# Moving two small sums of VectorE behind the first maxima of a local attention, and one projection into other PSUM banks

**Profiler page.** How to read it: one execution, slowest core, us unless ns; L and a number is a source line. 1 busy time by engine, 2 the same in 40 slices (tenths; PEclk the granted TensorE clock), 3 DMA queues, 4 the chain that set the end, 5 groups by cost and what they waited for, 6 DMA issues and landing times. The chain is left out here.

```text
span 1595.5 us, 21574 instructions
## 1 busy us (share of the span) xinstructions
PE 1540.3 (97%) x7420; PEld 929.9 (58%) x7420; DVE 671.3 (42%) x1897; ACT 592.8 (37%) x1592; POOL 539.7 (34%) x509
## 2 busy tenths in 40 slices
PE   7999999999899999999999999999999999999998
PEld 6665555555455555554444488567667667667443
DVE  3453445343554444453443301235345345444634
ACT  5232445353433333332221212356456456456111
POOL 0011335254533332333000100456556456546400
PEclk9999999999999999999999999999999999999999
DMA  8510310100111111134111903110010010100322
GB/s 260 130 66 3 74 24 1 24 1 1 27 28 27 27 28 27 53 109 143 53 53 43 240 27 83 37 28 15 1 41 15 2 41 15 28 15 2 132 79 79
DMA packets 110725, 82.98 MB, mean 52 GB/s; under 512 B 51424, under 2 KB 99808, under 8 KB 110208
## 3 DMA queue, kind: packets, MB, share of 16 engines
q1 hardware_dynamic: 107920, 71.82, 16.4%
q0 software_dynamic: 2384, 9.08, 2.0%
q10 hardware_dynamic: 288, 0.49, 0.1%
HBM read 68.27 MB, written 11.01 MB: 50 GB/s over the span
## 5 line engine op out<-in xcount | busy, mean ns | idle before, releaser
L1093 POOL TENSOR_SCALAR work_odd<-work_odd 128x64 f32<-128x64 f32 (+8 forms) x224 | 260.5, 1177 | 199.4 <-DVE work_odd L1165 167.4
L1093 POOL TENSOR_SCALAR work<-work 128x256 f32<-128x256 f32 (+7 forms) x160 | 197.8, 1239 | 337.6 <-DVE work L1162 337.2
L776 PE MATMUL PS<-hT,w_slots 128*128 128x512 f32 x544 | 258.8, 594 | 4.3 <-DVE queries L2505 1.8
L1144 DVE CUSTOM_DVE_ANT_0 PS<-PS,work_odd 128x64 f32<-128x64 f32 (+4 forms) x192 | 105.3, 558 | 186.4 <-PE PS L992 176.4
L1054 ACT ACTIVATE work<-PS 128x256 f32<-128x256 f32 (+3 forms) x192 | 80.5, 433 | 253.0 <-PE PS L1020 252.6
L1054 ACT ACTIVATE work_odd<-PS 128x384 f32<-128x384 f32 (+3 forms) x228 | 99.6, 462 | 175.1 <-PE PS L1020 174.2
L992 PE MATMUL PS<-keys,queries 128*128 128x512 f32 (+4 forms) x512 | 138.7, 394 | 0.0
L1063 ACT ACTIVATE work_odd<-PS,work_odd 128x64 f32<-128x64 f32 (+8 forms) x224 | 123.7, 557 | 29.7 <-DVE work_odd L1144 27.9
L776 PEld LDWEIGHTS PS<-hT,w_slots 128*128 128x128 f32 x544 | 92.7, 191 | 65.5 <-issue 64.6
L992 PEld LDWEIGHTS PS<-keys,queries 128*128 128x128 f32 x512 | 84.1, 190 | 51.3 <-issue 39.4
L1063 ACT ACTIVATE work<-PS,work 128x257 f32<-128x257 f32 (+9 forms) x160 | 91.9, 574 | 50.7 <-DVE work L1153 27.8
(11 more groups left out here) (344 smaller groups left out, 2326.1 us busy)
## 6 DMA issues: line engine op xcount, KB each, us to landing
w_slots<-w_mem_kv SPq DMA_DIRECT2D x16, 512.0 KB, 4.3
w_slots<-w_in_odd SPq DMA_DIRECT2D x13, 512.0 KB, 4.6
w_slots<-w_in_even SPq DMA_DIRECT2D x12, 512.0 KB, 4.4
work<-x SPq DMA_DIRECT2D x8, 512.0 KB, 8.8
w_slots<-w_in_even SPq DMA_DIRECT2D x16, 256.0 KB, 4.6
work<-w_out_even SPq DMA_DIRECT2D x8, 512.0 KB, 6.5
work_odd<-x SPq DMA_DIRECT2D x8, 512.0 KB, 4.3
x_scratch<-work_odd SPq DMA_DIRECT2D x8, 512.0 KB, 2.9
```

Source lines behind the costliest of these rows:

```text
L776: return nc.tensor.matmul(PS[:, bank, :], w[:, m, :], hT[:, m, cut], start=m == 0, stop=m == KT - 1)
L1093: ins = nc.gpsimd.tensor_scalar(cut, cut, coef[:, p["col"]:p["col"] + 1], None, ALU.mult)
L1144: ins = nc.vector.tensor_tensor_reduce(out=lg, in0=lg, in1=u["tr"]["bias"](p), scale=1.0, scalar=3e38, op0=ALU.add, op1=ALU.min, accum_out=mn)
```

**Starting point.**

| | before |
|---|---|
| median of 3 runs | 1596.56 us (1594.46 to 1596.62) |
| the profiled execution | 1597.32 us, span 1595.5 us |
| TensorE matmuls busy | 1540.3 us, 97% |
| VectorE busy | 671.3 us, 42% |
| ScalarE busy | 592.8 us, 37% |
| GpSimd busy | 539.7 us, 34% |
| mean granted clock of TensorE | 0.996 |

**Computes.**

```
def even_layer(h, mem_n, ...):
    (c_q, c_kv, k_rope, g_mla, q_swa, k_swa, v_swa, g_swa,
     q_mem, g_mem) = split_cols(h @ w_in, EVEN_SPLITS)
    o_mla = mla_attention(c_q, c_kv, k_rope, ...) * silu(g_mla)
    o_swa = banded_attention(q_swa, k_swa, v_swa, pos, table, SWA_WINDOW, sinks) * silu(g_swa)
    o_mem = memory_attention(q_mem, mem_n, w_mem_kv) * silu(g_mem)
    return concatenate([o_mla, o_swa, o_mem], axis=-1) @ w_out
```

**Patch.** The product of the local keys goes to banks 4 and 5 in place of 2 and 3, and no longer waits for VectorE's second turn of the queries. In the swa stage, VectorE's setup makes the sums `right_1` and `right_2` for two of the four blocks of `hT`, and the evacuation step of the first product (`p1`) makes the other two. The two sums of the weights that this step made before (`own[2]`, `own[3]`) are made in the step of the second product; the steps after it take their far and cross sums one step later, four of them in one step. The planner is given 2.8 us in place of 1.4 us for `p1`'s step, and the products wait for the steps that now make their operands.

```
-    def local_keys(pe, b):
-        pe.wait_ge(first_turned, 2)
-        return project("feat", wsl[:, 0], b, None)
-    even_jobs.append((cols(we, (0, E_KSWA, P)), local_keys, copy_out(flat2(swk))))
+    even_jobs.append((cols(we, (0, E_KSWA, P)), "feat", copy_out(flat2(swk))))
     first_job = len(even_jobs) - 6
-    even_banks = lambda n: {0: 0, 1: 2, 2: 4, 3: 6, 4: 0, 5: 2}.get(n - first_job, 2 * (n % 2))
+    even_banks = lambda n: {0: 0, 1: 2, 2: 4, 3: 6, 4: 0, 5: 4}.get(n - first_job, 2 * (n % 2))
...
+    def near_sums(js):
+        for j in js:
+            nc.vector.tensor_tensor(right_1[:, j, :], hT_12[:, j, :], hT_11[:, j, :], ALU.subtract)
+            nc.vector.drain()
+            nc.vector.tensor_tensor(right_2[:, j, :], hT_22[:, j, :], right_1[:, j, :], ALU.subtract).then_inc(right_made, 1)
+        return nc.vector.drain()
+
     def right_sums(dve):
-        for j in range(H):
-            nc.vector.tensor_tensor(right_1[:, j, :], hT_12[:, j, :], hT_11[:, j, :], ALU.subtract)
-            dve.drain()
-            nc.vector.tensor_tensor(right_2[:, j, :], hT_22[:, j, :], right_1[:, j, :], ALU.subtract).then_inc(right_made, 1)
-        dve.drain()
+        near_sums(range(H // 2))
...
         if at == 0:
-            after[0] += [far_sum(0), far_sum(1)]
-            after[1] += [far_sum(2), far_sum(3)]
-            after[2] += [cross_sum(0), cross_sum(1)]
+            own = block_sums(nc.vector, left_of(3, 1), left_sums)
+
+            def first_left():
+                nc.vector.wait_ge(left_made, 1)
+                own[2]()
+                return own[3]()
+            after[0] += [first_left]
+            after[1] += [far_sum(0), far_sum(1)]
+            after[2] += [far_sum(2), far_sum(3), cross_sum(0), cross_sum(1)]
             after[3] += [cross_sum(2), cross_sum(3)]
...
-            own = block_sums(nc.vector, left_of(3, 1), left_sums)
-
-            def rest_of_first(bank):
-                nc.vector.wait_ge(left_made, 1)
-                own[2]()
-                return own[3]()
-            p1["dve"], p1["dve_us"] = rest_of_first, 1.4
+            p1["dve"], p1["dve_us"] = lambda bank: near_sums(range(H // 2, H)), 2.8
             p6["made"] = (left_made,)
             p6["emit"] = first_cross
-            p3["sums"], p7["sums"], p4["sums"] = (base,), (base, base + 1, base + 2), (base + 3, base + 4)
+            p3["sums"], p7["sums"], p4["sums"] = (base + 1,), (base + 1, base + 2, base + 3), (base + 3, base + 4)
```

**Forecast.** TensorE, busy 97% of the span, was taken as the bound, so only its gaps count. Gains of 1.3 + 1.5 + 1.5 less 0.1 make 4.2 us, from 1596.6 to 1592.4 us, range 1590.0 to 1594.8.

**Effect.** New time over old: 0.9962, so close to no change.

The changed kernel takes 1590.10 us (median of 6 runs, 1588.94 to 1591.92) against 1596.52 us before (6 runs, 1594.46 to 1596.62). The ratio is 0.9962, with a 95% interval of 0.9950 to 0.9973, so it is faster by 0.27 to 0.50%. The profiled execution took 1590.83 us, with a span of 1589.0 us.

What follows compares the result with a forecast made beforehand.

Steps and rivals of the forecast that it cites:

- Local keys, forecast 1.3 us: Ahead of the local keys' product: the 2.03 us wait ends with ScalarE's copy, start near 141.25 not 142.56, gaining 1.3 us.
- The first maxima move 1.5 us earlier, as two sums of the weights go behind them: Start of local attention: only two rest sums move behind the first maxima; with the drain about 1.5 us earlier.
- The gap is left at about 3.4 us, as the products stay where they are: Ahead of local attention's scores that reuse the first scores' bank: the 4.96 us gap shrinks to about 3.4 us.
- that products move into the gap: Local attention's gap, side case: if products move into it, the kernel takes about 1591 us.
- A gap of 3.4 us probably doesn't bring the clock down: Behind local attention's gap: TensorE's clock, 0.50 to about 434.3 before, probably stays up; if it falls, 1593.9 us.
- Without the clock's fall, 1.5 us are gained: Behind local attention's gap: the 1.2 GHz level costs some 1.7 us, of which 1.5 us is counted as gain.
- Given back: 0.1 us: Local attention: two more cross sums, about 1.5 us, ahead of the maximum at 445.65 cost 0 to 0.5 us, say 0.1.

**Why the prediction held, and where its steps missed.**

The forecast was 1592.4 us (1590.0 to 1594.8); 1590.1 us was measured, 0.1 us inside the range and 2.3 us faster than the likeliest case. That it is inside is in part luck: two steps of the sum failed, and up to 2.6 us came from places that it left out. The change touches two places: the product of the local keys, which waited for VectorE to free its banks, and the start of local attention, where TensorE stood still for 4.96 us.

**The main cause of the 6.4 us is that TensorE spends less time at its lower clock level.** Over the timed runs, (1 - mean granted clock) x span fell from 9.6 and 9.2 us (two sets of 21 runs before) to 5.0 us (6 runs after), some 4.4 us less. Of this, the part at the start of local attention (1.4 to 2.7 us) is shown by an experiment; where the rest comes from is open in part. The figure also counts low level while TensorE stands still, so it is rather too high. Waits and order bring the rest: 1.36 us ahead of the local keys' product, and about 1 us at the start of local attention; with these it makes 6.8 us, where 6.4 us were measured. The first pair of traces alone doesn't show it: there the figure falls by 1.8 us only (7.2 to 5.4 us), and 1.3 us of their 6.5 us are two waits for transfers of output weights, which varied from 0 to 1.4 us between traces of the kernel before.

*Local keys, forecast 1.3 us.* Right: the wait shrank from 2.03 to 0.67 us, and it ended with ScalarE's copy, as forecast.

*The first maxima move 1.5 us earlier, as two sums of the weights go behind them.* Right: the third scores, the first that wait for an exponential, came 12.51 us behind the stage's first matmul before and 11.06 us after, and it was these two sums that moved, while all sums of hT stayed ahead of the maxima.

*The gap is left at about 3.4 us, as the products stay where they are.* Missed; that products move into the gap had been named only as a side case, at about 1591 us. With the first product's VectorE step costed at 2.8 us in place of 1.4 us, the planner put one 512-column matmul into the gap, which became 2.02 and 0.39 us. With this number alone set back to 1.4, the matmul went behind the scores, the gap was 3.52 us, and the kernel took 1591.76 us, 1.7 us more than the changed one (in the traces, local attention took 1.56 us more).

*A gap of 3.4 us probably doesn't bring the clock down.* Missed: in the kernel with the 3.52 us gap the granted clock was at 0.50 from 427.7 to 431.1 us, in the one trace taken. With the matmul in the gap the clock stayed up here in both traces there are, that of the changed kernel and that of the moved sums alone. The Trainium skill, "TensorE: Matmul & The Clock Gate", section "HAM oscillation — how this bites in real kernels", tells of a kernel whose clock falls in a wait between bursts of matmuls, so that the next burst starts slow. With that section the trace agrees in kind: the low level lay on the work behind the gap, from 1.3 us after its end.

*Without the clock's fall, 1.5 us are gained.* Right in kind, small in size. With throwaway matmuls in the 4.96 us gap, its end and all else unmoved, the clock stayed at 1.00, local attention took 28.7 us in place of 30.1 us, and the kernel gained 2.6 us (ratio 0.9982 [0.9973, 0.9991]). The trace that the forecast read had a mild case, with the low level for 3.41 us. In two more traces of the kernel before the low level lasted 6.83 us and that part took 31.3 and 31.4 us, so the fall costs 1.4 us in the one case and 2.7 us in the other.

*Given back: 0.1 us.* Too small; 1.3 us were measured: a new wait of 0.76 us behind the step in which VectorE makes four sums, and 0.54 us of small waits (0.20 and 0.34 us) at the start of the stage. What order alone brings is then 1.45 us of earlier scores and a matmul of 0.88 us (14.0 us / 16) in the gap, less 1.3 us, or 1.0 us; as a check, the stage with the gap filled and that of the changed kernel, both with the clock up, differ by 28.71 - 27.74 = 0.97 us.

*What the sum left out.* These steps make 1.4 us, 1.0 us, and 1.4 to 2.7 us of clock, in all 3.8 to 5.1 us. The rest, 1.3 to 2.6 us, lies elsewhere, and the forecast didn't count it; by the mean clock of the timed runs it is mainly time at the lower clock. One part has a place: behind the 2.03 us wait ahead of the local keys the clock fell in 2 of the 5 traces that have this wait unfilled, and in none of the 5 where it is shorter or filled; in both cases that product took 15.67 us in place of 14.0 us, 1.7 us. Filling this gap alone gave 1.1 us (0.9994 [0.9985, 1.0003]), which fits such a share but is not clear of noise. The falls near 304, 1014 and 1486 us lie in work that the change leaves as it was. Of three traces of the kernel before one has the fall near 304 us and two that near 1486 us; the latent attention took 260.4 us in the three traces of all ten with the first of these, and 258.7 to 258.8 us in the seven without. Whether the change makes them rarer, by shifting the work behind it, or whether the runs after had few of them by chance, stays open: the new banks alone gained 4.0 us, more than their wait and that fall can explain, with 2.4 us less lost time, and their trace has no fall but that behind the unchanged gap. Nor do the parts add: the moved sums alone gained 4.1 us, and both together not 8.1 but 6.4 us. The Trainium skill, "TensorE: Matmul & The Clock Gate", section "What's actually happening", says that the chip's watch over activity runs freely, and that the number of slow matmuls at one kernel's start differs from run to run for that reason. The three traces of the kernel before agree in kind, inside the kernel: they have falls at 305 and 431, at 428 and 1486, and at 142, 428 and 1487 us.

**What to carry to other kernels.**

Where TensorE bounds a kernel, count a gap twice: its length, and the slow work behind it. Here a gap of 4.96 us cost a further 1.4 to 2.7 us, and one matmul of 0.88 us moved into what the change left of it, by one number in a planner, was worth 1.7 us. A fill that does nothing useful is the cheap test of this: it leaves the gap's end where it is, and what is gained is the clock's part. And read the mean granted clock of all timed runs beside the one trace: the first trace of the kernel before lost 7.2 us by its clock record, where the timed runs of that kernel lost 9.2 and 9.6 us in the mean. That trace also held 1.4 us of waits for transfers that another trace of the same kernel did not have at all.

**What the runs showed of the hardware.**

- Level and length: in ten traces of this kernel's family each fall is to 0.50, the 1.2 GHz level, and lasts 3.41 or 6.83 us. The one near 104 us is in all ten, 3.41 us long in some and 6.83 us in others, in work that is the same.
- Short waits too: the clock fell behind a wait of 2.03 us that followed eight transposes (2 of 5 traces), behind waits of 1.48 and 0.32 us among transposes in latent attention (near 304 us, 3 of 10), and at the start of the last projection, at the end of a wait of 0.71 us behind the thin end of the attention before it (near 1486 us, 3 of 10). At the gap of 4.96 us it fell in 5 of 5 traces, behind 3.52 us in the one trace there is, and behind 2.02 us with a matmul and 0.39 us in none of 2. With 3.6 us of throwaway matmuls in the gap of 4.96 us, and 1.5 us of it left, it fell in none of 2.
- A fall can begin in the gap or behind it: in the second trace of before at 428.0 us, 0.9 us ahead of the scores that ended the gap at 428.89 us, and in the first at 430.90 us, 0.1 us behind those at 430.80 us. The two that began in the gap lasted 6.83 us, the three that began behind it 3.41 us. Five traces are few for a rule.
